# Every fourth modulation chunk of the first output projection as one-column products on TensorE

### Which function is being tuned?

```python
mod = silu(c) @ w_ada + b_ada                     # 2048 x 12288
shift1, scale1, gate1, shift2, scale2, gate2 = split(mod, 6)
h = rms(x, norm1_w) * (1 + scale1) + shift1
...                                               # input projection, two mixers
x = x + gate1 * (mixed @ w_out)                   # w_out: 2048 x 2048
h2 = rms(x, norm2_w) * (1 + scale2) + shift2
...                                               # feed-forward, then the second block
```

### What does the change do?

In stage `w_out` the order of chunks in a group goes from V S V S V S V S to V S V S V S P S. A chunk P is a modulation chunk that VectorE no longer touches: TensorE takes it straight from the ring buffer, as 16 float32 products with one moving column each (the condition vector), accumulated into spare columns of a bank of the half that the current group does not use. It does so ahead of the group's fourth weight chunk. The ring buffer of P is free when these products are done. At the end VectorE adds the 16 columns to `gain` in two further operations. TensorE's loop over the stage's two iterations is written out.

```diff
--- before.py
+++ after.py
@@ -98,12 +98,13 @@
     def __init__(self, tally, name, iters, groups, cpg, order):
         self.name, self.iters, self.groups, self.cpg, self.order = name, iters, groups, cpg, order
         self.body = len(order)
-        self.per = {k: order.count(k) for k in "SV"}
+        self.per = {k: order.count(k) for k in "SVP"}
+        self.run = 3 if "P" in order else 4
         self.n0 = tally["n"]
-        self.before = {k: tally[k] for k in "SV"}
+        self.before = {k: tally[k] for k in "SVP"}
         self.g0 = tally["g"]
         tally["n"] += iters * self.body
-        for k in "SV":
+        for k in "SVP":
             tally[k] += iters * self.per[k]
         tally["g"] += iters * groups
         self.g1 = tally["g"]
@@ -117,7 +118,7 @@
 
 
 def plan():
-    tally = {"n": 0, "g": 0, "S": 0, "V": 0}
+    tally = {"n": 0, "g": 0, "S": 0, "V": 0, "P": 0}
     ph = []
 
     def add(name, iters, groups, cpg, order=None):
@@ -134,7 +135,7 @@
     add("ada1", 8, 0, 4, "VVVV")
     add("w_in", 4, 2, 4, "SV" * 8)
     add("glu", 1, 2, 2)
-    add("w_out", 2, 2, 4, "VS" * 8)
+    add("w_out", 2, 2, 4, "VSVSVSPS" * 2)
     ffn("ffn1")
     ffn("ffn2")
     add("w_in_2", 4, 2, 4)
@@ -310,6 +311,7 @@
         pre_act, pre_pool, par_ready, inverse = sem("pre_act"), sem("pre_pool"), sem("par_ready"), sem("inverse")
         gelu_done, y_split, pool_zero = sem("gelu_done"), sem("y_split"), sem("pool_zero")
         wf_split, wf_in = sem("wf_split"), sem("wf_in")
+        cond_mm = sem("cond_mm")
         tile_done, tile_free = sem("tile_done"), sem("tile_free")
         heads_squared, heads_summed, heads_read, heads_root, heads_rstd, heads_spread, heads_normed = (sem(n) for n in (
             "heads_squared", "heads_summed", "heads_read", "heads_root", "heads_rstd", "heads_spread", "heads_normed"))
@@ -360,7 +362,7 @@
 
         def used(p, it, j):
             n = p.nth(it, j) + 1
-            return {"S": (lo_ready, n), "V": (acc_step, CK * n)}[p.order[j]]
+            return {"S": (lo_ready, n), "V": (acc_step, CK * n), "P": (cond_mm, n)}[p.order[j]]
 
         def stream(sp, name, head=True, rest=True):
 
@@ -385,7 +387,7 @@
                     kind = p.order[j]
                     if mixed:
                         at_ = p.order[:j].count(kind)
-                        src_ = src(it, at_) if kind == "S" else src(it, 0, at_)
+                        src_ = src(it, at_) if kind == "S" else src(it, 0, at_ // p.run * 4 + at_ % p.run if kind == "V" else 4 * at_ + 3)
                     else:
                         src_ = src(it, j)
                     sp.dma_start(raw[j % RING][:, :, :], src_).then_inc(raw_landed[j % RING], 16)
@@ -432,6 +434,18 @@
                                skip_group_check=True)
             mm.then_inc(mod_sum, 1)
 
+        def condition_pe(pe, p, it, g):
+
+            j = [e for e, k in enumerate(p.order) if k == "P"][g]
+            pe.wait_ge(bank_free[1 - g], group_index(p, it, 1) if g == 0 else group_index(p, it + 1, 0))
+            landed(pe, p, it, j)
+            for m in range(4):
+                o = SEQ + 4 * (2 * it + g) + m
+                for t in range(CK):
+                    mm = pe.matmul(ps[:, (5, 1)[g], o:o + 1], raw[j % RING][:, t, P * m:P * m + P], cond[:, CK * 3 + t:CK * 3 + t + 1],
+                                   start=(t == 0), stop=(t == CK - 1), skip_group_check=True)
+            mm.then_inc(cond_mm, 1)
+
         def acc_of(buf, it):
             return buf[:, it, :] if isinstance(it, int) else buf[:, bass.ds(it, 1), :].rearrange("p a n -> p (a n)")
 
@@ -458,8 +472,10 @@
                     if p.order[j] == "V":
                         if acc is not None:
                             v = p.order[:j].count("V")
-                            quad = it * (p.per["V"] // 4) + v // 4
-                            condition(eng, p, it, j, acc(quad, v % 4) if callable(acc) else acc_of(acc, quad), v % 4)
+                            quad = it * (p.per["V"] // p.run) + v // p.run
+                            condition(eng, p, it, j, acc(quad, v % p.run) if callable(acc) else acc_of(acc, quad), v % p.run)
+                        continue
+                    if p.order[j] == "P":
                         continue
                     if first and norm and sj == 1:
                         pending(lambda: split(eng, p, it, j))
@@ -532,6 +548,8 @@
                         pe.wait_ge(ms_ready, NORMS.index(norm) + 1)
                     if beside:
                         beside(it * p.per["S"] + j)
+                    if p.per["P"] and c == 3:
+                        condition_pe(pe, p, it, g)
                     if c == 0:
                         pe.wait_ge(bank_free[half], group_index(p, it, g))
                     if ready(c) is not None:
@@ -551,7 +569,9 @@
                 body(0, norm, within)
             for it in range(p.iters if beside else 0):
                 body(it)
-            loop(pe, 1 if norm or within else p.iters if beside else 0, p.iters, body)
+            for it in range(p.iters if p.per["P"] else 0):
+                body(it)
+            loop(pe, 1 if norm or within else p.iters if beside or p.per["P"] else 0, p.iters, body)
 
 
         linked = {"dve": 0, "act": 0, "pool": 0}
@@ -2214,6 +2234,10 @@
                 def scale2():
                     dve.wait_ge(mod_sum, 20)
                     link(dve, "dve", dve.tensor_tensor(gain[:, :], ps[:, 1, 0:16], bada[:, SCALE2:SCALE2 + 16], ALU.add))
+                    for g in range(2):
+                        some = gain[:, :].rearrange("p (i g m) -> p i g m", i=2, g=2)[:, :, g, :]
+                        ins = dve.tensor_tensor(some, some, ps[:, (5, 1)[g], SEQ:SEQ + 16].rearrange("p (i g m) -> p i g m", i=2, g=2)[:, :, g, :], ALU.add)
+                    link(dve, "dve", ins)
                     link(dve, "dve", dve.tensor_scalar(gain[:, :], gain[:, :], 1.0, None, ALU.add))
                     link(dve, "dve", dve.tensor_tensor(gain[:, :], gain[:, :], vecs[:, V_N2:V_N2 + 16], ALU.mult))
 
@@ -2231,7 +2255,7 @@
                 p = byname["w_out"]
                 pe.wait_ge(bank_free[0], group_index(p, 1, 0) + 1)
                 for g in range(4):
-                    pe.wait_ge(acc_step, CK * (p.before["V"] + 4 * g + 4))
+                    pe.wait_ge(acc_step, CK * (p.before["V"] + p.run * (g + 1)))
                     gather(pe, accb2[:, g, :], 1, 4 * g)
                 norm_pe(pe, "norm2")
                 ffn_pe(pe, "ffn1", ACT0["norm2"])
```

### Where does the old version spend its time?

How to read it: one execution, slowest core, us unless ns; L and a number is a source line. 1 busy time by engine, 2 the same in 40 slices (tenths; PEclk the granted TensorE clock), 3 DMA queues, 4 the chain that set the end, 5 groups by cost and what they waited for, 6 DMA issues and landing times.

```text
span 3303.4 us, 57521 instructions
## 1 busy us (share of the span) xinstructions
PE 3132.1 (95%) x25282; PEld 3072.8 (93%) x25282; DVE 1927.0 (58%) x1816; ACT 1210.0 (37%) x1058; POOL 201.6 (6%) x194
## 2 busy tenths in 40 slices
PE   3399978899999999999999999999999999999999
PEld 2399858799999999999999999999899999999999
DVE  7999768776444444745445544564556554555454
ACT  2254433333333333433333333343334333333333
POOL 3344130000000000000000000000030000000000
PEclk6699969899999999999999999999999999999999
DMA  9776608678555555555555555567635555555554
GB/s 336 250 260 241 237 31 289 217 259 283 179 183 190 183 186 190 181 176 170 175 178 171 173 178 178 169 190 135 124 127 179 182 188 186 184 190 180 189 183 136
DMA packets 328703, 630.47 MB, mean 191 GB/s; under 512 B 22453, under 2 KB 24009, under 8 KB 328281
## 3 DMA queue, kind: packets, MB, share of 16 engines
q1 hardware_dynamic: 317512, 624.79, 57.8%
q10 hardware_dynamic: 11040, 3.51, 0.5%
HBM read 626.16 MB, written 2.10 MB: 190 GB/s over the span
## 4 chain that ended last, share of the span: by engine, by line
PE 81%; DVE 3%; issue 1%; ACT 1%; DVEq 0%; ACTq 0%
PE ps L545 23%; PE ps L546 23%; PE ps L547 23%; PE ps L1861 2%; PE ps L1863 2%; PE ps L1862 2%; PE ps L1898 1%; PE ps L1899 1%; PE ps L1900 1%; DVE w_lo L412 1%; DVE accb L426 0%; ACT w_hi L407 0%; PE ps L1802 0%; PE ps L1776 0%; PE ps L1812 0%
## 5 line engine op out<-in xcount | busy, mean ns | idle before, releaser
L412 DVE TENSOR_TENSOR w_lo<-raw,w_hi 128x2048 fp32r<-128x2048 f32 x496 | 1141.0, 2301 | 1229.5 <-ACT w_hi L407 1229.3
L407 ACT ACTIVATE w_hi<-raw 128x2048 fp32r<-128x2048 f32 x496 | 949.8, 1915 | 1777.9 <-PE ps L547 1550.9
L545 PE MATMUL ps<-act_hi,w_hi 128*128 128x256 f32 (+1 forms) x4288 | 1221.9, 285 | 46.0 <-DVE w_lo L412 23.1
L546 PE MATMUL ps<-act_lo,w_hi 128*128 128x256 f32 (+1 forms) x4288 | 1219.0, 284 | 0.0
L547 PE MATMUL ps<-act_hi,w_lo 128*128 128x256 f32 (+1 forms) x4288 | 1217.3, 284 | 0.0
L545 PEld LDWEIGHTS ps<-act_hi,w_hi 128*128 128x128 f32 x4288 | 814.1, 190 | 49.4 <-issue 29.4
L545 PE MATMUL ps<-hid_hi,w_hi 128*128 128x256 f32 (+1 forms) x2880 | 814.4, 283 | 7.1 <-DVE w_lo L412 7.1
L546 PEld LDWEIGHTS ps<-act_lo,w_hi 128*128 128x128 f32 x4288 | 813.8, 190 | 0.0
L547 PEld LDWEIGHTS ps<-act_hi,w_lo 128*128 128x128 f32 x4288 | 813.4, 190 | 0.0
L547 PE MATMUL ps<-hid_hi,w_lo 128*128 128x256 f32 (+1 forms) x2880 | 812.4, 282 | 0.0
L546 PE MATMUL ps<-hid_lo,w_hi 128*128 128x256 f32 (+1 forms) x2816 | 794.5, 282 | 0.0
(11 more groups left out here) (328 smaller groups left out, 2050.1 us busy)
## 6 DMA issues: line engine op xcount, KB each, us to landing
raw<-in_w_ada SPq DMA_DIRECT2D x96, 1024.0 KB, 5.1
raw<-in_ffn_w_gate SPq DMA_DIRECT2D x88, 1024.0 KB, 5.0
raw<-in_ffn_w_up SPq DMA_DIRECT2D x88, 1024.0 KB, 5.0
raw<-in_ffn_w_down SPq DMA_DIRECT2D x88, 1024.0 KB, 5.1
raw<-in_w_in SPq DMA_DIRECT2D x64, 1024.0 KB, 6.3
raw<-in_w_ffn_gate SPq DMA_DIRECT2D x44, 1024.0 KB, 5.0
raw<-in_w_ffn_up SPq DMA_DIRECT2D x44, 1024.0 KB, 5.1
raw<-in_w_ffn_down SPq DMA_DIRECT2D x44, 1024.0 KB, 5.1
```

The costliest lines, as they stand in the source:

```text
L407: act.activation(w_hi[b][:, :, :], raw[j % RING][:, :, :], ACT.Copy).then_inc(hi_ready, 1)
L412: dve.tensor_tensor(w_lo[b][:, :, :], raw[j % RING][:, :, :], w_hi[b][:, :, :].bitcast(F32), ALU.subtract).then_inc(lo_ready, 1)
L545: pe.matmul(o, whi, hi[:, k, cols], start=(k == 0 and not (shared and m % 2)), stop=False)
L546: pe.matmul(o, whi, lo[:, k, cols], start=False, stop=False)
```

### How fast was the old version?

| | |
|---|---|
| median of 3 runs | 3310.92 us (3303.84 to 3312.99) |
| the profiled execution's own time | 3305.19 us |
| its span | 3303.4 us |
| TensorE busy (matmul) | 3132.1 us, 95% of the span |
| VectorE busy | 1927.0 us, 58% |
| ScalarE busy | 1210.0 us, 37% |
| mean granted TensorE clock | 0.968 of full speed |

### What did the forecast say?

The prediction took TensorE, running almost without gaps in this stage, to bound the kernel; VectorE's relief gains nothing, bursts add 14 us and late loads 6 us, together 20 us, giving 3331 us, range 3321 to 3339.

### Did it help?

The kernel now needs 0.74% more time.

The median of four runs with the change is 3330.66 us (3329.29 to 3332.12), against 3308.26 us before (four runs, 3303.84 to 3312.99). The recorded ratio of the runs is 1.0074, with a 95% interval of 1.0062 to 1.0085; the two medians alone give 1.0068. The profiled execution took 3332.12 us.

The account below looks back on a forecast made before the run.

Parts of the forecast that it names:

- second term: Ring buffer of the fourth modulation chunk freed about 8 us later, delaying weight loads: about 2 us at three boundaries, 6 us.
- VectorE's saved time buys nothing: Between third and fourth splits VectorE has slack, so the 3.1 us saved per group shorten no wait that ends last.
- the way named to end at 3310 us: Lighter VectorE closes the 3.19 us gaps ahead of third chunks, some 5 us three times, cancelling the products; faster 0.04.
- The bursts, 3.5 us each: On TensorE ahead of each group's fourth chunk, where it does not wait: 16 products, 3.63 us; four groups, 14.2 us.
- The late ring buffer: Next group's second modulation load waits, second weight load queues behind, landing after 7.5 to 8 us: 6 us over three boundaries.
- the assumption that nothing follows a burst: On TensorE in this stage, each burst was priced at its own 3.63 us, with nothing added for the products behind it.
- the sum: Whole kernel: 14 us of bursts plus 6 us of late loads, 20 us slower, 3331 us; slower 0.86.

Follow-up runs that it names:

- VectorE's relief alone: Against the kernel before: fourth modulation chunk loaded but left out of the result, buffer freed on landing, one four-column constant product per burst; 3308.07 us, ratio 1.0004.

### Why was the prediction right, and where its second term was not?

The main cause of the 22.4 us (3308.26 to 3330.66 us) is the time of the products themselves: TensorE works in this stage almost without gaps, and four bursts of 3.5 us, 14.0 us, were put where it did not wait. With bursts of 64 columns on constant operands and the ring buffer freed as soon as its load had landed, which takes away the late loads and the low clock behind the bursts and leaves the bursts, the stage from its first product to the gather still took 115.60 us against 101.28 before; with the bursts cut to one product each and the buffer freed on landing, 102.19 us. Run side by side, these two kernels took 3324.13 and 3308.07 us, 16.1 us apart, and the bursts are all that they differ in.

- **VectorE's saved time buys nothing: right.** The forecast was that the chunk taken off VectorE, about 3.1 us in each group, lay in slack, because VectorE there waits for ScalarE and that for TensorE. With VectorE relieved in this way, one product left of each burst and the buffer freed on landing, the kernel took 3308.07 us, a ratio of 1.0004 (0.9995 to 1.0014), and the 3.2 us waits ahead of the third chunk stayed. This also rules out the way named to end at 3310 us, that a lighter VectorE closes those waits.
- **The bursts, 3.5 us each: right.** They took 3.49 to 3.50 us, 14.0 us in all; the forecast's 14.2 us is a slip, since four times the 3.63 us that it read make 14.5 us. That their place made them costly is shown by the same bursts one chunk earlier, ahead of the third chunk, where TensorE waits anyway: 3313.08 us and 7.0 us on the stage in place of 25.6.
- **The late ring buffer, 2 us at each of three boundaries, 6 us: right in mechanism, incomplete in its price, and not additive.** The buffer that came free only after the burst held up the loads behind it, and the second of them landed after 7.5 us, as estimated. But what this costs is not waiting alone. With one product in place of sixteen and the late release kept, TensorE's waits rose by 5.5 us, close to the 6 forecast, but the stage grew by 9.9 us, mostly because the clock stays low longer behind longer waits. With the full change the waits rose by only 2.2 us, and the longer low clock behind them cost some 3 us more: the weight chunk behind the burst was itself slow, and the load arrived during it. With 64 columns, behind which that chunk ran at full clock, the waits rose by 5.8 us.
- **The step that failed is the assumption that nothing follows a burst.** The forecast priced the burst from one of the same kind in a later stage (3.63 us), behind which the products went on at full clock (1.00 for the next 4.70 us). Behind each of the change's bursts the granted clock fell to 0.50 for 3.4 us, which by an estimate at half rate cost 6.8 us in all, and the sum had no term for it. With 64 moving columns in place of one the burst took the same 3.5 us, and no burst was followed by a fall.
- **Why the sum still fitted.** Predicted were 14 + 6 = 20 us, measured 22.4. In the stage, 11.6 us came on top of the bursts in place of 6: 2.2 us of waits and 9.4 us of clock, some 3 us of it behind the longer waits and the rest behind the bursts. The low clock behind the bursts and the late loads hide each other: with 64 moving columns, which takes that low clock away, the stage was 2.1 us shorter; with the buffer freed on landing, which takes the late loads away, 3.7 us; with both 11.3 us, while the whole times fell by 0.4, 1.7 and 6.5 us. The stage's 25.6 us are from the profiled pair, whose spans differ by 26.9 us, and code outside the stage, which is the same, varies by some microseconds from run to run. That the predicted 3331 us lies so close to 3330.66 is partly luck: the median before was 3310.92 us then and is 3308.26 us with one run more.

The Trainium skill, "TensorE: Matmul & The Clock Gate", Part 1, describes a gate with two rates, half and full, set by how busy the engine has been, and its section "HAM oscillation — how this bites in real kernels" ties a fall to gaps in which the engine idles. The trace agrees on the two rates (0.51 and 1.00 behind the first burst). On the gaps it differs: the records show TensorE busy without a gap from the start of the burst (3.50 of 3.50 us, then 1.10 of 1.10 us) to the fall, and the measurement decides.

### What carries over to other kernels?

Work moved off an engine is worth what the wait that ends last loses, and work moved onto the engine that sets the pace costs its full time unless it is put where that engine waits; the same 16 products cost 7.0 us ahead of the third chunk and 25.6 us ahead of the fourth. A buffer that changes its consumer also changes when the transfers behind it start, all of them, since the queue is in order. When two costs lie side by side, taking one away shows little: only both together show what they are worth.

### What did the runs show of the hardware?

Sixteen float32 products against 128x128 weights are recorded as 32 matmuls and at full clock take 3.5 us with one moving column and with 64: about 0.109 us a record. The Trainium skill, "TensorE: Matmul & The Clock Gate", section "LDWEIGHTS (loading the stationary operand)", gives a time that depends on the weights' columns alone; by its formula an estimate of 107 ns for 128 columns. The trace agrees with 109 ns.

A burst of one-column products can pull the clock down although the engine never stops, and whether it does varies from run to run. An unchanged burst of 32 records later in the kernel was followed by full clock in the profile before, but ran itself partly at the low clock and was followed by 0.50 in the profile after. Stretches during and behind it, before and after:

```profile
834.80:838.30 3.50, 3.50 (x35) 3.50 (x33) 0.00 (x0) 1.91 (x1) 0.00 (x0) 1.00 0.92 300
838.30:843.00 4.70, 4.70 (x42) 4.70 (x42) 2.47 (x2) 0.00 (x0) 0.00 (x0) 1.00 0.16 32
```

```profile
858.80:863.50 4.70, 4.70 (x34) 4.70 (x33) 0.00 (x0) 1.91 (x1) 0.00 (x0) 0.73 0.67 223
863.50:867.50 4.00, 4.00 (x19) 4.00 (x20) 2.47 (x2) 0.00 (x0) 0.00 (x0) 0.50 0.04 6
```

That one burst makes up about 3 of the 4.2 us that the profiled run with the change lost behind the stage. What in the engine decides it was not tried further. Of the bursts with 64 columns none of eight was followed by a fall. Of those with one column it was four of four with the change, four of four one chunk earlier, and three of four with the ring buffer freed on landing, counting those where the clock fell within the burst.

The 64 columns were of a constant tile, and the one column of the change was not, but the constant alone does not keep the clock up. The later burst multiplies by one column of ones, in the same code in all eight kernels, and in five of the eight profiles the clock fell during it or within 1.5 us behind it, with TensorE busy throughout. Behind it in the kernel with VectorE's relief alone:

```profile
841.30:844.70 3.40, 3.40 (x19) 3.40 (x18) 1.76 (x1) 0.00 (x0) 0.00 (x0) 0.50 0.17 21
```
